# Retention and attention of a hybrid backbone: row loads in four slots, pool scale folded into the pool weights, norm and gate in one operation per head, attention's small buffers moved

## The chip, the cores and the metric

The kernel runs on 8 cores of one Trainium2 chip. Each core does the whole first layer and the keys and values of the second for all tokens, and the attention and the output for its own 256 of the 2048 latent tokens. The metric is the device time of the slowest core in microseconds (us); a comparison takes the median of several runs.

## What is computed

There are two layers, all in float32. The first has a retention mixer (4 heads of 128, chunks of 128 tokens, both directions) beside a pooling mixer (4 groups of 128 channels); the second is differential attention (8 heads, two softmaxes each) over 2304 keys. The parts that the change touches:

```
# first layer (even_mixer), h = modulated rmsnorm(x), T = 2048 tokens + 256 of context
q, k, v, g_r, p, g_p = split(h @ w_in)
o    = retention forward + retention backward          # per head, chunks of 128
ret  = head_layernorm(o) * silu(g_r)                    # (o - mean) * rsqrt(var + eps) * gate
y    = einsum('btgc,gcd->btgd', pooled - p, pool_w)
pool = (y * pool_scale) * silu(g_p)
out  = concatenate([ret, pool]) @ w_out
# second layer (odd_mixer)
a    = softmax(q1 k1) - lam * softmax(q2 k2);  o = rmsnorm(a v) * subln * silu(g)
```

## The kernel before

**Stages.** Each core has five instruction streams (TensorE or PE, VectorE or DVE, ScalarE or ACT, GpSimd or POOL, and SyncE or SP, which issues nearly all DMAs in the order of its code and waits before each for what that DMA needs). The order on every engine is written out by hand; semaphores join them. The work is: projections of the first layer in three passes over 18 token tiles (`qk0`, `vg0`, `pg0`; the products land in DRAM as rows of 1024 numbers: q and k, v and gate, pool and gate), the retention stage (`sp_ret`, `pe_ret`, `dve_ret`, `act_ret`, `pool_ret`), then passes `out0`, `k1`, `v1`, `q1`, `g1`, then attention (`sp_att`, `pe_att`, ...), then `out1`. At the end of a stage the engines meet in a barrier (`stage_end`): each signals that it has drained and waits for the other three compute engines.

**The retention stage** goes through 18 chunks in 20 steps (`a` = 0 to 19, `chunk_runs`). In step `a`, PE turns q and k of chunk `a` (L1847), turns the pool half of `mix` of chunk `a-1` (L1828), pools (L1863, L1865), makes the scores (L1873), the pool product (L1878) and the state update U = k^T v (L1884), then the output `o` of chunk `a-1` in twelve pairs (L1896 with v, L1898 with the forward state, L1899 with the backward state `back_in`), and turns the retention half of `mix` of chunk `a-2` (L1828). fp32 matmuls appear twice each in the trace, so that 4 heads are "x8".

**What is loaded.** Each step loads, through SP, 512 KB of q and k (`qk_in`), 512 KB of pool and gate rows (`pg_in`, with two edges `halo_in`), 256 KB of v and 256 KB of gate (the two halves of `vg_in`, by two different DMAs) and 256 KB of backward state (`back_in`), and stores 512 KB of `mixT` in two halves. All these buffers have two slots. Chunk `a+1`'s v goes into the slot that `o` of chunk `a-1` still reads, so `next_v` waits for that output:

```
def next_v(a, j):
    e.wait_ge(s_f_o, a)              # PE has finished o of chunk a-1
    load_v(a + 1, 1 - j)             # v, 256 KB, L1662
    load_back(a + 1, 1 - j)          # backward state, 256 KB, L1672
```

U of step `a+1` needs that v; `o` of step `a+1` needs that backward state only one U later. The gate half is loaded in the step in which it is used (L1702).

**DVE in a step** (`dve_ret`): sum, mean and centring of `o` of chunk `a-2` (L1754 to L1758), forward state (L1763), decayed q (L1770), variance (L1774), masked scores (L1777), `o_norm` = centred `o` times 1/sqrt(var) (L1780, waits for POOL's L1815, L1817), `mix` = `o_norm` times gate (L1785), and the pool half, `mix` = pool product times `gate_scaled` (L1792). `gate_scaled` is made by POOL in each step (L1812, pool gate times `pool_scale`); POOL also scales k (L1806).

**The start of attention.** Attention's small buffers (`amax`, `nbias`, `sums`, ... `o_gated`) lie behind `probT` (6 KB per partition) in memory, where pass `q1` keeps its turned results `yT_hi`, `yT_lo`. Those are stored to DRAM (L1057) while pass `g1` runs. So DVE, in front of its work on the second tile of pass `g1` (L1410), waits until that store has landed, and sets `o_gated` to zero (`dve_att_early`, L2036).

Of the kernel before, what the change touches and what calls it, by code (L numbers as in the profile page):

```python
# [28 lines left out]
RH = 4  # L29
# [14 lines left out]
Q_SLOTS = 4  # L44
HB = 512
# [97 lines left out]
def build(nc, A, out):  # L143
# [36 lines left out]
    with ctx:  # L180
# [119 lines left out]
        vg_in = sb("vg_in", [P, 2, D], at=ret)  # L300
# [12 lines left out]
        o_norm = sb("o_norm", [P, RH, P], at=ret)  # L313
        mix = sb("mix", [P, KC, P], at=ret)
        gate_scaled = sb("gate_scaled", [P, PG * P], at=ret)
# [18 lines left out]
        probT = sb("probT", [P, 3, 4, P], at=att)  # L334
# [13 lines left out]
        o_gated = sb("o_gated", [P, 2, P], at=att)  # L348
        skip_to(idle_end, att)
# [1088 lines left out]
        def dve_pass(e, p, step=None):  # L1438
# [8 lines left out]
            def body(i, first, last):  # L1447
                for j in range(2):
# [21 lines left out]
                    if p == NP_ - 2 and L == 1:  # L1470
                        dve_att_early(e)
# [96 lines left out]
        s_vr_in = [sem(f"s_vr_in{j}") for j in range(2)]  # L1568
        s_gr_in = [sem(f"s_gr_in{j}") for j in range(2)]
# [7 lines left out]
        s_f_g = sem("s_f_g")  # L1577
# [12 lines left out]
        s_f_on = sem("s_f_on")  # L1590
# [68 lines left out]
        def sp_ret(e):  # L1659

            def load_v(c, j):
                e.dma_start(vg_in[:, j, 0:HB], vg0[c, :, 0:HB]).then_inc(s_vr_in[j], 16)  # L1662

            def next_v(a, j):

                e.wait_ge(s_f_o, a)
                load_v(a + 1, 1 - j)
                load_back(a + 1, 1 - j)
# [15 lines left out]
            def body(a, j, v):  # L1684
# [3 lines left out]
                if a == 1:  # L1688
                    next_v(a, j)
                if has(a, 0, NT - 2):  # L1690
# [4 lines left out]
                    e.wait_ge(s_f_g, a + 1)  # L1695
# [3 lines left out]
                if has(a, 0, NT):  # L1699
                    if has(a, 2, NT):  # L1700
                        e.wait_ge(s_f_mixr, a - 1)
                    e.dma_start(vg_in[:, j, HB:], vg0[a, :, HB:]).then_inc(s_gr_in[j], 16)  # L1702
                if has(a, 2, NT - 1):
                    next_v(a, j)
# [42 lines left out]
        def dve_ret(e):  # L1747
# [3 lines left out]
            def body(a, j, v):  # L1751
# [15 lines left out]
                if has(a, 0, NT):  # L1767
# [3 lines left out]
                    ins.then_inc(s_f_qd, 1)  # L1771
                if has(a, 2, NT + 2):
# [5 lines left out]
                if has(a, 2, NT + 2):  # L1778
                    e.wait_ge(s_f_rs, a - 1)
                    e.tensor_tensor(o_norm[:, :, :], o_cent[:, :, :], heads(head_rstd[:, :]), ALU.mult)\  # L1780
                        .then_inc(s_f_on, 1)
                    e.wait_ge(s_gr_in[j], 8 * (a - j))
                    ge(e, s_f_rTT, a - 2 if has(a, 3, NT + 2) else 0)
                    e.wait_ge(s_f_on, a - 1)
                    e.tensor_tensor(mix[:, 0:RH, :], o_norm[:, :, :],  # L1785
# [631 lines left out]
```

## Time and profile before

| | us |
|---|---|
| median of 3 runs | 1778.47 |
| lowest of them | 1775.51 |
| the profiled execution | 1781.55 |
| its span on the slowest core (core 4), on which the rows are | 1779.5 |
| spans of the 8 cores | 1745.5 to 1779.5 |
| retention stage (core 4, from the trace) | about 672 to 864 |
| start of attention (core 4) | about 1548 |

The rows of the trace are times of core 4 from the start of its span. "Idle before, releaser" says how long an engine stood still before an instruction and what ended that wait. A matmul's end is modelled, so steps are measured from start to start.

### The profile page before, as it was taken

What the parts mean: (1) busy time and instruction counts of PE and PEld (TensorE: products, weight loads), DVE (VectorE), ACT (ScalarE), POOL (GpSimd) and SP (SyncE); (2) the same over time, 40 slices, a digit from 0 to 9 for tenths busy, and PEclk for the clock granted to TensorE, in tenths of its full rate; (3) what the DMA queues carried; (4) which work ended last, traced back from release to release, by engine and by line L of the source; (5) the groups of instructions that cost most, each with busy time, mean ns of one, the idle gap of its engine ahead of it and who ended that gap; (6) DMA issues with size and microseconds to landing.
All of it is one profiled execution on the core that took longest, in us unless ns stands there. A gap on an engine that the chain in (4) does not pass through costs nothing.

```text
span 1779.5 us, 22177 instructions; the slowest of 8 cores (1745.5 to 1779.5 us)
## 1 busy us (share of the span) xinstructions
PE 1710.4 (96%) x8649; PEld 1435.1 (81%) x8649; DVE 891.3 (50%) x1345; ACT 553.7 (31%) x859; POOL 538.0 (30%) x471
## 2 busy tenths in 40 slices
PE   7999999999999997989999999999999999889997
PEld 2788888888788887888888888888888888768886
DVE  5765545665333325787421225565632222479982
ACT  2433312112242112232221233333321112268872
POOL 0433330111122122333133443332321111148863
PEclk8999999999999999998888999999999999989999
DMA  9565557777577758898334454666664445666631
GB/s 295 161 176 175 168 151 220 220 220 215 135 190 187 175 149 257 225 249 257 131 137 166 156 176 131 191 197 194 175 188 122 118 119 151 194 219 237 225 127 48
DMA packets 176089, 321.44 MB, mean 181 GB/s; under 512 B 13297, under 2 KB 95345, under 8 KB 175985
## 3 DMA queue, kind: packets, MB, share of 16 engines
q1 hardware_dynamic: 175410, 317.93, 60.1%
q0 software_dynamic: 576, 2.10, 0.4%
q8 instruction: 69, 1.13, 0.3%
q14 instruction: 34, 0.28, 0.1%
HBM read 214.60 MB, written 105.38 MB: 180 GB/s over the span
## 4 chain that ended last, share of the span: by engine, by line
PE 85%; DMA 6%; DVE 3%; ACT 2%; issue 2%; SPq 1%; POOL 1%; DVEq 0%; ACTq 0%; POOLq 0%
PE ps L1517 68%; DMA vg_in<-vg 4%; PE ps L2143 2%; PE ps L2156 2%; PE ps L1494 2%; PE ps L2144 2%; PE ps L2115 1%; DMA ada<-in_ada_shift 1%; PE ps L618 1%; DVE amax L2255 1%; PE ps L1884 1%; PE ps L1504 1%; PE ps L1899 1%; PE ps L1898 1%; PE ps L1896 1%
## 5 line engine op out<-in xcount | busy, mean ns | idle before, releaser
L1517 PE MATMUL ps<-whi,a_hi 128*128 128x512 f32 x1792 | 566.0, 397 | 1.9 <-DVE a_lo L1377 1.7
L1517 PE MATMUL ps<-wlo,a_hi 128*128 128x512 f32 x1792 | 558.5, 393 | 0.0
L1517 PE MATMUL ps<-whi,a_lo 128*128 128x512 f32 x1792 | 558.2, 393 | 0.0
L1517 PEld LDWEIGHTS ps<-whi,a_lo 128*128 128x128 f32 x1792 | 341.2, 190 | 71.4
L1517 PEld LDWEIGHTS ps<-wlo,a_hi 128*128 128x128 f32 x1792 | 341.2, 190 | 71.3
L1517 PEld LDWEIGHTS ps<-whi,a_hi 128*128 128x128 f32 x1792 | 335.6, 191 | 68.8 <-issue 4.3
L1272 ACT ACTIVATE a_hi<-a_raw 128x1024 fp32r<-128x1024 f32 x112 | 118.3, 1056 | 407.9 <-DVE a_raw L1370 214.0
L1161 POOL TENSOR_TENSOR wlo<-w_raw,whi 128x1024 fp32r<-128x1024 f32 x48 | 119.0, 2479 | 337.9 <-ACT whi L1168 337.9
L1377 DVE TENSOR_TENSOR a_lo<-a_raw,a_hi 128x1024 fp32r<-128x1024 f32 x112 | 160.8, 1436 | 89.5 <-ACT a_hi L1272 89.5
L1406 DVE COPY y_out<-ps 128x512 f32<-128x512 f32 (+1 forms) x54 | 46.9, 869 | 298.2 <-ACT y_out L1285 160.7
L1188 POOL TENSOR_TENSOR y_out<-t_cos,t_sin 128x1024 f32<-128x1024 f32 x38 | 95.0, 2500 | 232.2 <-DVE t_sin L1398 232.2
L1370 DVE TENSOR_SCALAR a_raw<-ps,scale,shift 128x128 f32<-128x128 f32 x272 | 89.8, 403 | 40.8 <-PE ps L1494 40.7
L1285 ACT ACTIVATE y_out<-ps 128x512 f32<-128x512 f32 x36 | 21.5, 597 | 284.9 <-PE ps L1517 284.9
L1427 DVE SCALAR_TENSOR_TENSOR t_sin<-ps,rstd,gate_post 128x1024 f32<-128x1024 f32 x19 | 24.4, 1283 | 159.1 <-POOL rstd L1194 159.1
L2255 DVE TENSOR_REDUCE amax<-ps 128x1 f32<-128x512 f32 (+1 forms) x128 | 90.9, 748 | 20.8 <-PE ps L2144 20.1
L2222 ACT ACTIVATE prob<-ps,nbias 128x1024 f32<-128x1024 f32 (+2 forms) x96 | 85.4, 901 | 20.7 <-DVE nbias L2260 20.7
L2143 PE MATMUL ps<-k_st,q_st 128*128 128x512 f32 (+1 forms) x160 | 67.2, 420 | 17.9 <-ACT prob L2222 17.1
L1391 DVE TENSOR_TENSOR t_cos<-ps,rope_in 128x1024 f32<-128x1024 f32 x38 | 46.5, 1224 | 62.5 <-PE ps L1517 60.0
L2156 PE MATMUL ps<-v_in,probT 128*128 128x128 f32 x576 | 71.2, 279 | 0.0
L2156 PEld LDWEIGHTS ps<-v_in,probT 128*128 128x128 f32 x576 | 68.5, 196 | 0.0
L1202 POOL TENSOR_TENSOR y_out<-t_sin,x_in_s 128x1024 f32<-128x1024 f32 (+1 forms) x20 | 58.9, 2947 | 31.3 <-DVE t_sin L1427 28.0
L1293 ACT ACTIVATE t_cos<-ps 128x1024 f32<-128x1024 f32 x20 | 20.5, 1026 | 153.9 <-PE ps L1517 153.9
(198 smaller groups left out, 1947.7 us busy)
## 6 DMA issues: line engine op xcount, KB each, us to landing
a_raw<-hT SPq DMA_DIRECT2D x54, 512.0 KB, 7.0
x_in_s<-in_x_all SPq DMA_DIRECT2D x36, 512.0 KB, 6.0
k_st<-kT SPq DMA_DIRECT2D x16, 1152.0 KB, 10.7
hT<-a_raw SPq DMA_DIRECT2D x34, 512.0 KB, 3.6
w_raw<-in_od_w_in SPq DMA_DIRECT2D x32, 512.0 KB, 6.2
w_raw<-in_ev_w_in SPq DMA_DIRECT2D x20, 512.0 KB, 7.1
qk<-y_out SPq DMA_DIRECT2D x18, 512.0 KB, 5.2
vg<-y_out SPq DMA_DIRECT2D x18, 512.0 KB, 3.9
```

The lines of the kernel that those rows point to most:

```text
L1161: e.tensor_tensor(wlo[p % 2][:, i, :], w_raw[:, w_slot(p, i), :], whi[p % 2][:, i, :], ALU.subtract)\
L1188: e.tensor_tensor(y_out[:, j, :], t_cos[:, :], t_sin[:, :], ALU.add).then_inc(s_y, 1)
L1202: e.tensor_tensor(y_out[:, j, cols], t_sin[:, cols], x_in[:, j, cols], ALU.add).then_inc(s_y, 1)
L1272: e.activation(a_hi[j][:, :, :], a_raw[:, j], ACT.Copy).then_inc(s_hi, 1)
L1370: last = e.tensor_scalar(a_raw[:, j, k, :], xT[:, k, :], scale[:, l, k, stream:stream + 1], shift[:, l, k, stream:stream + 1], ALU.mult, A ...
L1377: e.tensor_tensor(a_lo[j][:, :, :], a_raw[:, j], a_hi[j][:, :, :], ALU.subtract).then_inc(s_split, 1)
L1406: e.tensor_copy(y_out[:, j, 0:w], y[:, 0:w]).then_inc(s_y, 1)
L1517: mm = e.matmul(y_ps[j][:, b, :], a[:, k, :], w[:, k, b * HB:(b + 1) * HB], start=(k == 0 and a is a_hi[j] and w is hi), stop=(k == KC - 1 ...
L2143: e.matmul(out_, q[:, 0, m, :], k[:, m, a:b], start=True, stop=False)
L2156: mm = e.matmul(O_ps, probT[:, PT_SLOT[g], b, :], v_in[:, parity(h), kt, :], start=(kt == 0), stop=(kt == NT - 1))
L2222: e.activation(dst[:, a:b], S_ps[:, a:b], ACT.Exp, bias=nbias[:, j, m:m + 1], accum_out=sums[:, j, m, c:c + 1]).then_inc(s_exp, 1)
L2255: e.tensor_reduce(amax[:, m, c:c + 1], S_ps[:, a:b], AX.X, ALU.max).then_inc(s_mx, 1)
```

## The change

It does four things.

1. `vg_in` has four slots instead of two. Each chunk's v and gate come as one DMA of 512 KB, two steps ahead (`load_vg(a + 2)`), and with its own semaphore for each slot. It is issued after the pool rows of chunk `a+2`, once DVE has used the gate of the chunk whose slot it takes (`s_f_mixr`). `next_back` still waits for `o` of chunk `a-1` and loads the backward state alone, whose buffer keeps two slots.
2. `pool_scale` is multiplied into `pool_w` once, on DVE in step 0; POOL's `gate_scaled` goes, and DVE multiplies the pool product with the gate straight from `pg_in`. So the next load into `pg_in` waits for DVE's product (`s_f_mixp`) and no longer for POOL.
3. `o_norm` goes: for each head one scalar_tensor_tensor makes (centred `o` times 1/sqrt(var)) times gate. On DVE the pool half now comes ahead of the retention half.
4. In attention `probT` is placed behind the small buffers, which now lie where `t_sin` was; only ACT's first write of `probT` waits for the stores of pass `q1`. `dve_att_early` goes; `o_gated` is cleared after the second row of maxima of the first unit.

```diff
-            def load_v(c, j):
-                e.dma_start(vg_in[:, j, 0:HB], vg0[c, :, 0:HB]).then_inc(s_vr_in[j], 16)
-
-            def next_v(a, j):
+            def load_vg(c):
+                e.dma_start(vg_in[:, c % VG_SLOTS, :], vg0[c]).then_inc(s_vg_in[c % VG_SLOTS], 16)
+
+            def next_back(a, j):
 
                 e.wait_ge(s_f_o, a)
-                load_v(a + 1, 1 - j)
                 load_back(a + 1, 1 - j)
...
                     load_qk(e, a + 2, j)
                     e.wait_ge(s_f_dT, a + 1)
-                    e.wait_ge(s_f_g, a + 1)
+                    e.wait_ge(s_f_mixp, a + 1)
                     if a + 2 == NT - 2:
                         sp_stored(e, BACK + 1)
                     load_pg(e, a + 2, j)
-                if has(a, 0, NT):
                     if has(a, 2, NT):
                         e.wait_ge(s_f_mixr, a - 1)
-                    e.dma_start(vg_in[:, j, HB:], vg0[a, :, HB:]).then_inc(s_gr_in[j], 16)
+                    load_vg(a + 2)
...
+                if a == 0:
+                    e.wait_ge(s_rc, 96)
+                    e.tensor_tensor(pool_w[:, :, :], pool_w[:, :, :], pool_scale.rearrange("p (g n) -> p g n", n=P),
+                                    ALU.mult).then_inc(s_f_w, 1)
...
                 if has(a, 0, NT):
                     ge(e, s_f_pTT, a)
-                    e.wait_ge(s_f_g, a + 1)
+                    e.wait_ge(s_pg_in[j], 24 * (a - j) + 48)
                     e.wait_ge(s_f_yp, a + 1)
-                    e.tensor_tensor(mix[:, RH:, :], yp_ps, gate_scaled.rearrange("p (h n) -> p h n", n=P), ALU.mult)\
+                    e.tensor_tensor(mix[:, RH:, :], yp_ps, pg_in[:, j, HB:].rearrange("p (h n) -> p h n", n=P), ALU.mult)\
                         .then_inc(s_f_mixp, 1)
+                if has(a, 2, NT + 2):
+                    ge(e, s_f_rTT, a - 2 if has(a, 3, NT + 2) else 0)
+                    e.wait_ge(s_vg_in[(a - 2) % VG_SLOTS], 16 * ((a - 2) // VG_SLOTS + 1))
+                    e.wait_ge(s_f_rs, a - 1)
+                    for h in range(RH):
+                        ins = e.scalar_tensor_tensor(out=mix[:, h, :], in0=o_cent[:, h, :], scalar=head_rstd[:, h:h + 1],
+                                                     in1=vg_in[:, (a - 2) % VG_SLOTS, HB + h * P:HB + (h + 1) * P],
+                                                     op0=ALU.mult, op1=ALU.mult)
+                    ins.then_inc(s_f_mixr, 1)
...
-        def dve_att_early(e):
-
-            e.wait_ge(s_yst, yT_stored(base(8, keeps_T)))
-            e.memset(o_gated[:, 1, :], 0.0).then_inc(s_rv, 1)
...
+                if x == 0:
+                    e.wait_ge(s_yst, yT_stored(base(8, keeps_T)))
...
+                if u == 0:
+                    e.memset(o_gated[:, 1, :], 0.0).then_inc(s_rv, 1)
```

What SP issues in one step of the retention stage, before (qk_in, pg_in and halo_in for two steps on, then the gate, then v and the backward state once `o` is done, then the two stores):

```order
L1611 DMA qk_in<-qk 128x1024
L1617 DMA pg_in<-pg 128x2x512
L1621 DMA halo_in<-pg 64x128 x2
L1702 DMA vg_in<-vg 128x512
L1662 DMA vg_in<-vg 128x512
L1672 DMA back_in<-back_st 128x512
L1707 DMA mixT<-mixT_s 128x512
```

And in the changed kernel, the same step:

```order
L1607 DMA qk_in<-qk 128x1024
L1613 DMA pg_in<-pg 128x2x512
L1617 DMA halo_in<-pg 64x128 x2
L1658 DMA vg_in<-vg 128x1024
L1667 DMA back_in<-back_st 128x512
L1701 DMA mixT<-mixT_s 128x512
```

One whole-row load stands where the gate's load stood, and nothing stands between it and the backward state's load but the wait for `o`.

What DVE does in one step of the retention stage, before:

```order
L1754 TENSOR_REDUCE head_sum<-ps 128x4
L1756 TENSOR_SCALAR head_mean<-head_sum 128x4
L1758 TENSOR_TENSOR o_cent<-ps,head_mean 128x512
L1763 SCALAR_TENSOR_TENSOR fwd_state<-fwd_state,c_dec,ps 128x128 x4
L1770 TENSOR_TENSOR qT_dec<-qkT,q_dec 128x512 x2
L1774 TENSOR_REDUCE head_var<-o_sq 128x4
L1777 TENSOR_TENSOR sc_masked<-ps,decay_mask 128x512
L1780 TENSOR_TENSOR o_norm<-o_cent,head_rstd 128x512
L1785 TENSOR_TENSOR mix<-o_norm,vg_in 128x512
L1792 TENSOR_TENSOR mix<-ps,gate_scaled 128x512
```

And in the changed kernel:

```order
L1748 TENSOR_REDUCE head_sum<-ps 128x4
L1750 TENSOR_SCALAR head_mean<-head_sum 128x4
L1752 TENSOR_TENSOR o_cent<-ps,head_mean 128x512
L1757 SCALAR_TENSOR_TENSOR fwd_state<-fwd_state,c_dec,ps 128x128 x4
L1764 TENSOR_TENSOR qT_dec<-qkT,q_dec 128x512 x2
L1772 TENSOR_REDUCE head_var<-o_sq 128x4
L1775 TENSOR_TENSOR sc_masked<-ps,decay_mask 128x512
L1780 TENSOR_TENSOR mix<-ps,pg_in 128x512
L1787 SCALAR_TENSOR_TENSOR mix<-o_cent,head_rstd,vg_in 128x128 x4
```

The pool half has moved ahead of the retention half, and two whole-width products have become four of a head each.

What DVE does from the end of pass `q1` to the first maxima of attention, before:

```order
L1377 TENSOR_TENSOR a_lo<-a_raw,a_hi 128x1024
L1435 TENSOR_TENSOR yT_lo<-ps,yT_hi 128x1024
L1410 TENSOR_TENSOR y_out<-t_cos,subln_s 128x1024
L2036 MEMSET o_gated 128x128
L1410 TENSOR_TENSOR y_out<-t_cos,subln_s 128x1024
L2255 TENSOR_REDUCE amax<-ps 128x1 x4
L2260 TENSOR_REDUCE nbias<-amax 128x1
```

And in the changed kernel:

```order
L1377 TENSOR_TENSOR a_lo<-a_raw,a_hi 128x1024
L1435 TENSOR_TENSOR yT_lo<-ps,yT_hi 128x1024
L1410 TENSOR_TENSOR y_out<-t_cos,subln_s 128x1024 x2
L2245 TENSOR_REDUCE amax<-ps 128x1 x4
L2250 TENSOR_REDUCE nbias<-amax 128x1
L2245 TENSOR_REDUCE amax<-ps 128x1 x4
L2250 TENSOR_REDUCE nbias<-amax 128x1
L2270 MEMSET o_gated 128x128
```

The memset and the wait in front of it have left the place between the two tiles of pass `g1`.

## Rows read from the trace of the kernel before

**Rows 1.** The page: the chain that ended last, by line, share of the span

```profile
PE ps L1517 68%; DMA vg_in<-vg 4%; PE ps L2143 2%; PE ps L2156 2%; PE ps L1494 2%; PE ps L2144 2%; PE ps L2115 1%; DMA ada<-in_ada_shift 1%; PE ps L618 1%; DVE amax L2255 1%; PE ps L1884 1%; PE ps L1504 1%; PE ps L1899 1%; PE ps L1898 1%; PE ps L1896 1%
```

**Rows 2.** Stretches: length, busy us (instructions) of each engine, clock, DMA share, GB/s

```profile
core 4: us, PE busy (x) PEld busy (x) DVE busy (x) ACT busy (x) POOL busy (x), PEclk, DMA share, GB/s
692.00:768.00 76.00, 64.68 (x530) 62.19 (x529) 57.49 (x102) 23.08 (x36) 25.73 (x29) 0.96 0.85 241
768.00:845.00 77.00, 69.80 (x559) 67.65 (x558) 62.10 (x109) 24.77 (x39) 27.56 (x32) 0.92 0.91 252
696.00:705.00 9.00, 7.39 (x65) 6.94 (x63) 7.08 (x14) 2.14 (x3) 3.36 (x4) 1.00 0.94 286
```

**Rows 3.** Waits between 692 and 845 us: total, times, longest

```profile
PE ps L1884 <- DMA vg_in<-vg: 17.4, 11, 4.1
```

**Rows 4.** One step in which v had come in time: start, duration, instruction

```profile
785.50 0.60 PE L1828 MATMUL ps<-ident_s,mix 128*128 128x128 f32 x4
790.37 1.06 PE L1884 MATMUL ps<-vg_in,k_scaled 128*128 128x128 f32 x8
791.27 0.39 PE L1896 MATMUL ps<-vg_in,sc_masked 128*128 128x128 f32 x2
794.04 0.63 PE L1828 MATMUL ps<-ident_s,mix 128*128 128x128 f32 x4
791.48 1.04 POOL L1806 TENSOR_TENSOR k_scaled<-qk_in,k_dec 128x512 f32<-128x512 f32 x1
791.54 1.52 DVE L1780 TENSOR_TENSOR o_norm<-o_cent,head_rstd 128x512 f32<-128x512 f32 x1 [0.80 <-POOL head_rstd L1817]
793.20 0.69 DVE L1785 TENSOR_TENSOR mix<-o_norm,vg_in 128x512 f32<-128x512 f32 x1
787.23 1.11 DVE L1763 SCALAR_TENSOR_TENSOR fwd_state<-fwd_state,c_dec,ps 128x128 f32<-128x128 f32 x4
```

**Rows 5.** Four of the eleven waits of PE for v, same columns

```profile
697.60 1.13 PE L1884 MATMUL ps<-vg_in,k_scaled 128*128 128x128 f32 x8 [0.99 <-DMA vg_in<-vg]
711.20 2.05 PE L1884 MATMUL ps<-vg_in,k_scaled 128*128 128x128 f32 x8 [4.09 <-DMA vg_in<-vg]
752.57 1.13 PE L1884 MATMUL ps<-vg_in,k_scaled 128*128 128x128 f32 x8 [0.67 <-DMA vg_in<-vg]
771.25 1.13 PE L1884 MATMUL ps<-vg_in,k_scaled 128*128 128x128 f32 x8 [0.18 <-DMA vg_in<-vg]
```

**Rows 6.** DMA issues 692 to 845 us: count, size, median us from issue to landing

```profile
vg_in<-vg SPq DMA_DIRECT2D x31, 256.0 KB, 5.7
back_in<-back_st SPq DMA_DIRECT2D x15, 256.0 KB, 6.3
```

**Rows 7.** SP's issues at the end of the step of 756 us

```profile
755.28 0.33 SPq L1702 DMA_DIRECT2D vg_in<-vg  x1
756.41 0.33 SPq L1662 DMA_DIRECT2D vg_in<-vg  x1
756.78 0.44 SPq L1672 DMA_DIRECT2D back_in<-back_st  x1
```

**Rows 8.** The start of attention, timeline of DVE, ACT, PE and SP

```profile
1554.05 0.17 DVE L2036 MEMSET o_gated<- 128x128 f32 x1 [14.09 <-DMA qT_lo<-yT_lo]
1554.13 1.16 DVE L1410 TENSOR_TENSOR y_out<-t_cos,subln_s 128x1024 f32<-128x1024 f32 x1
1555.50 2.75 DVE L2255 TENSOR_REDUCE amax<-ps 128x1 f32<-128x512 f32 x4 [0.20 <-DVEq L507]
1548.46 1.02 ACT L1289 ACTIVATE t_cos<-ps 128x1024 f32<-128x1024 f32 x1 [9.85 <-PE ps L1517]
1550.80 0.20 ACT L2323 ACTIVATE exp_start<-zero_col 128x1 f32<-128x1 f32 x1
1559.79 0.80 PE L2143 MATMUL ps<-k_st,q_st 128*128 128x512 f32 x1 [8.83 <-ACT prob L2222]
1562.30 0.89 SPq L1989 DMA_DIRECT2D k_st<-kT  x2
```

More of the change, by code:

```diff
@@ L299, in build @@
         qk_in[1] = sb("qk_in1", [P, D], at=ret)
-        vg_in = sb("vg_in", [P, 2, D], at=ret)
+        vg_in = sb("vg_in", [P, VG_SLOTS, D], at=ret)
         fwd_state = sb("fwd_state", [P, 2, RH, P], at=ret)
@@ L348, in build @@
         o_gated = sb("o_gated", [P, 2, P], at=att)
+        assert nc.sbuf_bytes_remaining >= t_sin_start - 4 * D, "the first unit's numbers are made while the last q is stored"
+        probT = sb("probT", [P, 3, 4, P], at=att)
         skip_to(idle_end, att)
@@ L1567, in build @@
         s_pg_in = [sem(f"s_pg_in{j}") for j in range(2)]
-        s_vr_in = [sem(f"s_vr_in{j}") for j in range(2)]
-        s_gr_in = [sem(f"s_gr_in{j}") for j in range(2)]
+        s_vg_in = [sem(f"s_vg_in{x}") for x in range(VG_SLOTS)]
         s_bs_in = [sem(f"s_bs_in{j}") for j in range(2)]
@@ L1688, in body @@
                 if a == 1:
-                    next_v(a, j)
+                    next_back(a, j)
                 if has(a, 0, NT - 2):
@@ L1777, in body @@
                     e.tensor_tensor(sc_masked[:, j], sc_ps, decay_mask[:, :, :], ALU.mult).then_inc(s_f_scm, 1)
[L1778 to L1785, printed above, removed]
-                                    vg_in[:, j, HB:].rearrange("p (h n) -> p h n", n=P), ALU.mult)\
-                        .then_inc(s_f_mixr, 1)
                 if has(a, 0, NT):
                     ge(e, s_f_pTT, a)
-                    e.wait_ge(s_f_g, a + 1)
+                    e.wait_ge(s_pg_in[j], 24 * (a - j) + 48)
                     e.wait_ge(s_f_yp, a + 1)
-                    e.tensor_tensor(mix[:, RH:, :], yp_ps, gate_scaled.rearrange("p (h n) -> p h n", n=P), ALU.mult)\
+                    e.tensor_tensor(mix[:, RH:, :], yp_ps, pg_in[:, j, HB:].rearrange("p (h n) -> p h n", n=P), ALU.mult)\
                         .then_inc(s_f_mixp, 1)
+                if has(a, 2, NT + 2):
[7 more added lines that the diff above has]
+                    ins.then_inc(s_f_mixr, 1)
                 if a >= NT - 1 and a != NT:
@@ L1881, in body @@
                     e.wait_ge(s_f_k, a + 1)
-                    e.wait_ge(s_vr_in[j], 8 * (a - j) + 16)
+                    e.wait_ge(s_vg_in[a % VG_SLOTS], 16 * (a // VG_SLOTS + 1))
                     for h in range(RH):
-                        mm = e.matmul(U_ps[:, h, :], k_scaled[:, j, h, :], vg_in[:, j, h * P:(h + 1) * P],
+                        mm = e.matmul(U_ps[:, h, :], k_scaled[:, j, h, :], vg_in[:, a % VG_SLOTS, h * P:(h + 1) * P],
                                       start=True, stop=True)
@@ L1895, in body @@
                     for h in range(RH):
-                        e.matmul(o_ps[:, h, :], sc_masked[:, i, h, :], vg_in[:, i, h * P:(h + 1) * P],
+                        e.matmul(o_ps[:, h, :], sc_masked[:, i, h, :], vg_in[:, (a - 1) % VG_SLOTS, h * P:(h + 1) * P],
                                  start=True, stop=False)
```

21 lines of the change are left out of this document (6 added, 15 removed).

## The prediction

> **What bounds the kernel now.** I read the chain of work that ended last first. Two thirds of it are the projections' matmuls, which the change leaves alone; the largest item that is no matmul is the load of `vg_in`, with 4% of the span, some 70 us [rows 1]. That is the time in which the chain ran through these DMAs, not what their removal is worth: PE had other work during most of each one. So the next view is the stage by stretches. In the retention stage PE is busy 64.68 of 76 us and 69.80 of 77 us [rows 2], so 18.5 us of 153 are idle. The list of waits names nearly all of it: 17.4 us in eleven waits at U, each ended by the landing of v [rows 3]. The loop is closed: PE ends `o` (chunk a-1), SP issues v (chunk a+1), it lands 5.7 us later in the median [rows 6], PE makes U and then the next `o`.
>
> How long is a step without that wait? In one where v had come in time PE went from the turn behind one `o` (785.50) to the next (794.04) in 8.54 us; U started 4.87 us and `o` 5.77 us after the first turn [rows 4]. Each DMA of the loop has to fit in front of those two offsets.
>
> The second place is the start of attention. DVE stood still 14.09 us until the last store of pass `q1` had landed, and did the second tile of pass `g1` only then [rows 8]. All engines wait for that tile in the barrier; PE's next matmul but for the first unit's first scores came after 8.83 us of standing still [rows 8].
>
> **Part 1, the load of v.** Issued two steps ahead, v has more than a whole step of 8.54 us beyond its 5.7 us; the wait at U goes. What is late next is the backward state: `next_back` still waits for `o`, its buffer still has two slots, and `o` of the next step needs it. Its landing time, 6.3 us in the median [rows 6], is above the 5.77 us in which PE is ready for it. So the wait moves from U to L1896, where PE has done U (790.37 to 791.27, 0.90 us [rows 4]) in the meantime.
>
> One end: back lands as long after `o` as v does now, since it takes v's place as first issue behind `o` (v at 756.41, back at 756.78 [rows 7]). Then each wait shrinks by 0.90 us or to nothing. Nine of the eleven are longer than 0.90 us (the shortest of them 0.99, the longest 4.09), two are 0.67 and 0.18 [rows 5]: 9 x 0.90 + 0.85 = 8.95 us saved. Other end: back lands where it does now, 0.37 us later issued and 0.6 us slower than v, 0.97 us behind it. Against 0.90 us of U that loses 0.07 us eleven times, 0.8 us. Both are possible because the bytes are the same: the whole row of 512 KB is now ahead of back, as gate and v were. But it is issued where the gate was, 1.1 us ahead of v's place (755.28 against 756.41 [rows 7]), and at 250 GB/s [rows 2] 1.1 us move 0.28 MB, about the extra 256 KB. I take a value nearer to the first end: **5.5 us saved**, ends -0.8 and 8.95.
>
> **Part 2, the pool scale.** The one product of 512 columns on DVE in step 0 costs about 0.7 us (L1785 has that size [rows 4]) and lies in front of the first masked scores, while the stage's first loads are still coming; taken as 0, at most 0.7. POOL loses 18 products; POOL is busy 53 of 153 us here [rows 2] and its product was not on the path. The load into `pg_in` now stands on SP behind DVE's pool half, which is due about when the masked scores and the pool product are done, some 0.8 us later than its issue now. It is needed one and a half steps on, so 0; but SP's order puts the whole-row load and then back behind it.
>
> **Part 3, norm and gate on DVE.** Before: `o_norm` 1.52 us and `mix` 0.69 us, after 0.80 us of waiting for POOL's 1/sqrt [rows 4]. After: the pool half fills that wait, and four products of one head each take about what the four of the forward state take, 1.11 us [rows 4]. `o_norm` took 0.83 us more than the equally large L1785; it began 0.06 us after POOL's `k_scaled` of 1.04 us (791.54 and 791.48 [rows 4]). That meeting stays, since both still wait for the same 1/sqrt, so I count 1.11 + 0.83 = 1.94 us: the retention half ends about 793.5 in the step of rows 4, 0.5 us ahead of the end of `o`. DVE's step gets shorter by some 1 us, but DVE isn't what PE waits for: 0 in time. The end of this product matters in another way: SP's whole-row load waits for it, and back's issue is queued behind that.
>
> The Trainium skill (SBUF — State Buffer, "Who interferes with whom") has it that a DVE instruction with two SBUF inputs and a GpSimd one that reads SBUF exclude each other for the whole instruction, whoever starts first. The 0.83 us agree with it; by it only the first of the four products would stand behind `k_scaled`, which is the figure used, and not each of them, which is the slow rival below.
>
> **Part 4, the start of attention.** Without the wait the second tile of `g1` runs once ACT's silu is there, 1548.46 + 1.02 us [rows 8], so until about 1550.7. Then the barrier waits for the next late one, ACT's table load and `exp_start`, done 1551.0 [rows 8]. So the maxima start at about 1551.3 and not at 1555.50 [rows 8]: **4.2 us saved**. Behind it the first units are a chain of DVE, ACT and PE, so this passes to the end, if the loads hold. The tightest is the second head's k, issued 1562.30 [rows 8] whatever DVE does; it has to be there for the third unit, which moves up by 4.2 us while the load doesn't. I count no loss; if the load had less in hand than that, part of the 4.2 is given back, and I put the bound at half of it, 2 us. Low end of the saving 2, high end 5 (the shorter standstill of PE). The memset, 0.17 us [rows 8], lies beside PE's scores.
>
> **Sum.** 5.5 + 4.2 = 9.7 us from the profiled 1781.55 gives 1771.9; that execution is 3.1 us above the median of the runs, so 1778.5 - 9.7 = **1769**. With both ends, -0.8 + 2 = 1 and 8.95 + 5 = 14 us: 1764 to 1777.
>
> **Rivals.**
>
> *The wait goes altogether* (steps of 8.54 us). Then all 17.4 us come back, and with them some of the slow clock: the granted clock of 0.96 and 0.92 [rows 2] is 3.0 + 6.2 = 9.2 us lost, and one stretch of it is seen right behind the longest wait, where U took 2.05 us and not 1.13 [rows 5]. 1778.5 - 4.2 - 17.4 = 1757, with the clock's 9.2 us 1748. For it: v's landing at times beats 4.87 us (rows 4's step), so back's could. Against it: a step moves 512 + 512 + 64 + 512 + 256 + 512 KB = 2.42 MB, in 8.54 us 284 GB/s on average, and the stage now runs at 241 and 252 with the DMA engines 0.85 and 0.91 busy; only short stretches reach 286 [rows 2]. Chance 0.17.
>
> The Trainium skill (TensorE: Matmul & The Clock Gate, "HAM oscillation — how this bites in real kernels") says that a burst behind a long wait for DMA starts at the low clock. By that rule the 9.2 us would follow the waits, which is the 1748 of this rival; the 2.05 us agree, but the shorter waits of rows 5 were followed by 1.13 us.
>
> *The DMA side is the bound.* Back comes as late as now, the stage gains nothing: 1778.5 - 4.2 + 0.8 = 1775. The DMA shares of rows 2 speak for it; against it, the extra 256 KB ahead of back have been on their way for 1.1 us by then [rows 7]. Chance 0.20.
>
> *Slower: back's issue slips behind `o`.* SP issues it behind the whole-row load, which waits for DVE's four products. If POOL or DVE's own gaps hold up each of the four by 0.83 us, they end 1.11 + 3.3 us after 791.54, at 796, 2 us behind the end of `o`; back is issued 2.3 us late, where it is 0.6 us late now, and 1.7 us in each of 16 steps are 27 us: 1778.5 + 27 - 4.2 = 1801. It decides from the point where the products end more than 0.3 us behind `o`; 1 us behind gives about 1785. Against it: one `k_scaled` per step. Chance 0.08.
>
> *The change at attention does nothing*, because another engine is late in the barrier: 1778.5 - 5.5 = 1773. I see none, 0.05.
>
> **How the numbers follow.** Forecast (1764 to 1774, likeliest 1769) 0.50, wait gone 0.17, DMA bound 0.20, slower 0.08, attention nothing 0.05. The range of 8 in 10 takes in the forecast, 1775 and 1773, and the wait-gone case down to about 1751: **1751 to 1782**. The bound of 2% is 35.6 us, about what a measurement of this kernel can tell from no change: below 1743 needs more than everything priced here (0.03); above 1814 needs the slow rival twice over or something unseen (0.02); within, 0.95.
>
> **What the changed profile would show.** Part 1: no wait of PE at U for `vg_in`; waits in front of L1896's counterpart for `back_in`, fewer than 11 us in all; DMA rate up to about 255 to 260 GB/s. If no wait is left, the first rival; if back takes over the full 17 us, the second; if back's issue trails the end of `o` by more than 0.4 us, the third. Part 3: the four products end ahead of `o`, the first of them long. Part 4: no wait of DVE for the stores, maxima within 2.5 us of the silu's end. The prediction fails if the granted clock changes on the slowest core, since 1% of clock is worth more than everything here.

## The result, and the profile of the changed kernel

| | before | changed |
|---|---|---|
| median, first comparison (10 runs each) | 1775.12 us | 1753.79 us |
| ratio to before, 95% interval | | 0.9872 [0.983, 0.9914] |
| the same pair again (e5) | 1771.26 | 1755.66; 0.993 [0.9895, 0.9966] |
| and again (e11) | 1766.36 | 1747.19; 0.9878 [0.984, 0.9916] |

The change makes the kernel faster by 0.3 to 1.7% (the three intervals taken together), in the mean by 19 us (the mean of the three ratios is 0.9893, of 1771 us). The forecast was 9.7 us. In some executions the cores of one half of the chip run at a lower clock throughout; the ratios leave these out, the medians don't (that of e3 below is high for it), and the first profile of the changed kernel has two such cores, so the rows below are those of its second profile, on core 3, the slowest (span 1749.2 us, cores 1726.6 to 1749.2).

The page, the chain that ended last (answers to [rows 1]):

```profile
PE ps L1515 67%; DMA mixT<-mixT_s 7%; PE ps L2131 2%; PE ps L2144 2%; PE ps L2132 2%; PE ps L2103 2%; PE ps L1492 2%; DMA ada<-in_ada_shift 1%; PE ps L618 1%; PE ps L1502 1%; ACT prob L2212 1%; PE ps L921 1%; DMA back_st<-x_sq 1%; DMA w_raw<-in_od_w_in 1%; ACT mixT_s L1735 1%
```

The load of `vg_in` is gone from the chain. In its place stands a store, that of the turned mix (`mixT_s`), which the prediction doesn't mention. The retention stage by stretches and its list of waits, same core (answers to [rows 2, 3]):

```profile
core 3: us, PE busy (x) PEld busy (x) DVE busy (x) ACT busy (x) POOL busy (x), PEclk, DMA share, GB/s
692.00:768.00 76.00, 67.53 (x565) 66.04 (x565) 54.27 (x120) 22.47 (x37) 17.14 (x23) 0.96 0.90 251
768.00:845.00 77.00, 66.02 (x559) 63.72 (x557) 55.89 (x123) 26.07 (x41) 16.73 (x23) 0.98 0.91 238
```

```profile
POOL head_var L1807 <- DVE head_var L1772: 114.2, 15, 9.0
ACT mixT_s L1735 <- DMA mixT<-mixT_s: 76.8, 12, 7.9
PEld ps L1820 <- ACT mixT_s L1735: 22.3, 12, 3.6
PE ps L1820 <- ACT mixT_s L1735: 19.5, 12, 3.3
```

On this core PE waits as long as before (core 3 of the kernel before: 19.5 us in twelve waits for v, core 4 17.4 us), but at another place: in front of its turn of the pool half (L1820), for ACT, and ACT waits for the store. Neither `vg_in` nor `back_in` is in the list. One turn of that loop and the next, in the timeline, with the other rows left out:

```profile
744.60 0.39 PE L1892 MATMUL ps<-back_in,qT_dec 128*128 128x128 f32 x2
746.83 0.60 PE L1820 MATMUL ps<-ident_s,mix 128*128 128x128 f32 x4
747.62 0.48 SPq L1667 DMA_DIRECT2D back_in<-back_st  x1
749.01 0.60 ACT L1735 ACTIVATE mixT_s<-ps 128x512 f32<-128x512 f32 x1 [6.38 <-DMA mixT<-mixT_s]
749.64 0.32 SPq L1701 DMA_DIRECT2D mixT<-mixT_s  x1
749.66 0.66 PE L1820 MATMUL ps<-ident_s,mix 128*128 128x128 f32 x4 [1.36 <-ACT mixT_s L1735]
...
754.53 0.39 PE L1892 MATMUL ps<-back_in,qT_dec 128*128 128x128 f32 x2
...
756.76 0.60 PE L1820 MATMUL ps<-ident_s,mix 128*128 128x128 f32 x4
756.95 0.33 SPq L1667 DMA_DIRECT2D back_in<-back_st  x1
...
759.22 0.60 ACT L1735 ACTIVATE mixT_s<-ps 128x512 f32<-128x512 f32 x1 [6.66 <-DMA mixT<-mixT_s]
759.85 0.32 SPq L1701 DMA_DIRECT2D mixT<-mixT_s  x1
759.87 0.66 PE L1820 MATMUL ps<-ident_s,mix 128*128 128x128 f32 x4 [1.64 <-ACT mixT_s L1735]
...
764.74 0.39 PE L1892 MATMUL ps<-back_in,qT_dec 128*128 128x128 f32 x2
```

`mixT_s` has one slot. ACT copies the turned retention half into it (749.01), SP stores it (749.64), and the next step's copy has to wait until that store has landed (759.22). The loop closes without PE: landing 9.58 us plus 0.63 us for the copy are the step, 10.21 us. PE had turned the next half at 756.76 and stood still at its following turn. Before, the same loop had room: the store landed in 6.2 us in the median, plus 0.6 us is well under a step of 8.54 us [rows 4], and ACT's copy was waiting for PE and not for the store. Before, core 4:

```profile
757.54 0.32 SPq L1707 DMA_DIRECT2D mixT<-mixT_s  x1
766.74 0.60 ACT L1741 ACTIVATE mixT_s<-ps 128x512 f32<-128x512 f32 x1 [6.27 <-PE ps L1828]
```

```profile
mixT<-mixT_s SPq DMA_DIRECT2D x29, 256.0 KB, 6.2
```

In the changed kernel all landings are longer (answers to [rows 6]):

```profile
mixT<-mixT_s SPq DMA_DIRECT2D x31, 256.0 KB, 8.2
...
vg_in<-vg SPq DMA_DIRECT2D x14, 512.0 KB, 9.1
back_in<-back_st SPq DMA_DIRECT2D x15, 256.0 KB, 9.1
```

8.2 + 0.6 us is more than a step of 8.54 us. This median is over both halves. The half that closes the loop, the retention half, lands later than the pool half: `mixT_s` to `mixT` at L1701, same core and stretch, and L1707 before, on core 4:

```profile
DMA to landing us min/median/max: 2.0/9.3/11.3
```

```profile
DMA to landing us min/median/max: 3.9/7.1/9.8
```

9.3 + 0.6 us are the mean step of this core, 9.9 us (167.7 us from the first to the eighteenth sum of heads, 17 steps). The loads could lengthen unpunished, the store could not.

The start of attention, timeline of DVE, ACT and PE (answers to [rows 8]):

```profile
1522.37 1.02 ACT L1289 ACTIVATE t_cos<-ps 128x1024 f32<-128x1024 f32 x1 [9.79 <-PE ps L1515]
...
1523.49 1.23 DVE L1410 TENSOR_TENSOR y_out<-t_cos,subln_s 128x1024 f32<-128x1024 f32 x1 [9.37 <-ACT t_cos L1289]
...
1524.70 0.20 ACT L2315 ACTIVATE exp_start<-zero_col 128x1 f32<-128x1 f32 x1
1524.96 2.75 DVE L2245 TENSOR_REDUCE amax<-ps 128x1 f32<-128x512 f32 x4 [0.24 <-ACTq L507]
...
1529.25 0.79 PE L2131 MATMUL ps<-k_st,q_st 128*128 128x512 f32 x1 [4.39 <-ACT prob L2212]
```

DVE now waits for ACT's silu alone, and the maxima start 1.57 us behind the silu's end (1523.39), 6.0 us before (1549.48 to 1555.50 [rows 8]). PE stands still 4.39 us where it stood 8.83.

### The profile page after: what moved, and what is told of

Same layout as the page of the kernel before. It is cut to its first block, busy times and chain, and to the rows that moved or that the text cites. A ratio compares the mean times of both kernels' runs of the same rounds, so it can differ in the third digit from the quotient of the medians.

```text
span 1774.8 us, 22162 instructions; the slowest of 8 cores (1732.6 to 1774.8 us)
## 1 busy us (share of the span) xinstructions
PE 1703.3 (96%) x8649; PEld 1428.8 (81%) x8649; DVE 880.3 (50%) x1382; ACT 553.7 (31%) x859; POOL 514.6 (29%) x453
## 4 chain that ended last, share of the span: by engine, by line
PE 84%; DMA 9%; ACT 2%; DVE 2%; SPq 1%; issue 1%; POOL 1%; ACTq 0%; DVEq 0%; POOLq 0%
PE ps L1515 68%; DMA mixT<-mixT_s 6%; PE ps L2131 2%; PE ps L2144 2%; PE ps L2132 2%; PE ps L1492 2%; PE ps L2103 2%; DMA ada<-in_ada_shift 1%; PE ps L618 1%; PE ps L1502 1%; ACT prob L2212 1%; PE ps L921 1%; DVE amax L2245 1%; DMA back_st<-x_sq 1%; DMA a_raw<-hT 0%
## 5 line engine op out<-in xcount | busy, mean ns | idle before, releaser
L1377 DVE TENSOR_TENSOR a_lo<-a_raw,a_hi 128x1024 fp32r<-128x1024 f32 x112 | 160.2, 1430 | 92.7 <-ACT a_hi L1272 92.7
L2245 DVE TENSOR_REDUCE amax<-ps 128x1 f32<-128x512 f32 (+1 forms) x128 | 91.1, 749 | 21.3 <-PE ps L2132 20.4
L2131 PE MATMUL ps<-k_st,q_st 128*128 128x512 f32 (+1 forms) x160 | 67.7, 423 | 13.5 <-ACT prob L2212 12.6
L911 POOL TENSOR_TENSOR x_n<-x_in_s,k_dec 128x512 f32<-128x512 f32 x17 | 18.4, 1080 | 160.6 <-DMA x_in_s<-vg 160.6
## 6 DMA issues: line engine op xcount, KB each, us to landing
k_st<-kT SPq DMA_DIRECT2D x16, 1152.0 KB, 12.6
```

The costliest lines, as they stand in the source:

```text
L1377: e.tensor_tensor(a_lo[j][:, :, :], a_raw[:, j], a_hi[j][:, :, :], ALU.subtract).then_inc(s_split, 1)
L2131: e.matmul(out_, q[:, 0, m, :], k[:, m, a:b], start=True, stop=False)
L2245: e.tensor_reduce(amax[:, m, c:c + 1], S_ps[:, a:b], AX.X, ALU.max).then_inc(s_mx, 1)
```

## The experiments

One table for all of them, since a single core is a poor witness here: on the cores of the kernel before, PE waited between 11.8 and 19.5 us for v. Each number is the mean over the 8 cores of the profiled execution. "Stage" runs from the first sum of heads (L1748 of the changed kernel) to the eighteenth, 17 steps; "idle" is PE not busy in it, "slow clock" its length times one minus the granted clock, which is read to two decimals. The two overlap where PE stands idle at the lower clock. "To the maxima" runs from the last `yT_hi` of pass `q1` to the first `amax`.

| kernel | median | ratio [95%] | stage | idle | slow clock | to the maxima |
|---|---|---|---|---|---|---|
| before | 1778.47 | 1 | 167.9 | 18.9 | 6.8 | 18.3 |
| e1, part 4 alone | 1764.82 | 0.9951 [0.991, 0.9992] | 170.0 | 19.2 | 8.8 | 14.6 |
| e2, parts 1 to 3 | 1760.28 | 0.9929 [0.9893, 0.9964] | 160.2 | 15.5 | 4.2 | 18.3 |
| e6, part 1 alone | 1751.41 | 0.9914 [0.988, 0.9948] | 156.3 | 12.8 | 0.4 | 18.0 |
| e7, parts 2 and 3 alone | 1771.16 | 1.0003 [0.997, 1.0036] | 171.4 | 21.3 | 9.1 | 17.9 |
| changed, first profile | 1753.79 | 0.9872 [0.983, 0.9914] | 159.1 | 15.1 | 3.3 | 13.8 |
| changed, again (e5) | 1755.66 | 0.993 [0.9895, 0.9966] | 155.3 | 12.2 | 2.6 | 14.2 |
| changed, again (e11) | 1747.19 | 0.9878 [0.984, 0.9916] | 152.2 | 9.8 | 1.8 | 13.9 |
| e3, changed, back later | 1762.8 | 0.9835 [0.9769, 0.9902] | 155.6 | 12.5 | 2.2 | 13.9 |
| e4, changed, `mixT_s` in two slots | 1738.23 | 0.9825 [0.9771, 0.9879] | 142.5 | 2.4 | 0.0 | 14.4 |
| e9, e4 again | 1733.26 | 0.9835 [0.9791, 0.9879] | 143.7 | 3.4 | 0.0 | 14.5 |
| e10, e4, back later | 1734.09 | 0.9806 [0.9766, 0.9846] | 144.3 | 3.7 | 0.2 | 14.7 |
| e8, before, `mixT_s` in two slots | 1765.36 | 0.9984 [0.9955, 1.0013] | 168.7 | 19.7 | 5.9 | 17.8 |

Ratios are each to the kernel before in runs on the same chip (its median there: 1771.31 us for e1 to e4, 1771.26 for e5 to e8, 1766.36 for e9 to e11), so medians from different chips compare less well than ratios do.

**e1, part 4 alone.** The edit is the placing of `probT` behind the small buffers, the wait moved to ACT, and the memset moved:

```diff
-            e.wait_ge(s_yst, yT_stored(base(8, keeps_T)))
-            e.memset(o_gated[:, 1, :], 0.0).then_inc(s_rv, 1)
+                if x == 0:
+                    e.wait_ge(s_yst, yT_stored(base(8, keeps_T)))
```

> The kernel before with part 4 alone (attention's small buffers moved, no wait of DVE for the stores of pass q1). Both theories of the retention stage say the same here: 4.2 to 4.5 us less (the time from ACT's last turned tile of pass q1 to the first maxima falls from 18.3 to 13.9 us on the mean of the cores, as in the changed kernel's trace), so about -4.4 us. Rival: the shorter standstill also changes what comes later (the clock, the loads of k and v); then the saving is clearly more, 10 us or so, and it would hold a large part of the 23 us that the whole change measured.

The maxima start 3.7 us sooner than before, and the rest of attention keeps its length in all kernels (146.4 to 147.3 us from 30 us behind the first maxima to the last). The ratio is 8.7 us with an interval from 1 to 16, which can't tell my 4.4 us from the rival's 10; the trace can, for neither the stage nor the rest of attention is shorter in it. So part 4 is a gain of about 4 us.

**e2, parts 1 to 3.** The changed kernel with attention as before (`dve_att_early` and the old order of the buffers kept):

```diff
+            e.wait_ge(s_yst, yT_stored(base(8, keeps_T)))
+            e.memset(o_gated[:, 1, :], 0.0).then_inc(s_rv, 1)
```

> The changed kernel with attention's buffers and the wait of DVE as before, so parts 1 to 3 alone. If the retention stage is worth what the two traces show from the first to the last centring of an output, 168.0 us against 159.1 us on the mean of the cores, it gives -9 us. Rival: the cores that end last gain more than the mean, because a wait of PE for v is followed by slow clock there (cores 4 and 5 of the kernel before lost 18 us in the pass behind the stage); then -15 to -20 us on the slowest core.

The stage is 7.7 us shorter than before, the start of attention is as before. The ratio is 12.6 us, between my 9 and the rival's 15 to 20, and its interval (6 to 19 us) takes in both. The product of the ratios of e1 and e2 is 0.988, that of the whole change: the parts add up.

**e3, the backward state issued later.** In the changed kernel `next_back` is issued a good 4 us later, behind the store of the next step's pool half:

```diff
                     e.dma_start(mixT[a - 1][:, RH:, :], mixT_s[:, RH:, :]).then_inc(s_f_pst, 16)
+                if has(a, 3, NT):
+                    next_back(a - 1, 1 - j)
...
-                if has(a, 2, NT - 1):
-                    next_back(a, j)
```

> The changed kernel with the backward state's load issued one place later on SP, behind the next step's store of the pool half, some 4 us later. The prediction's reading (the o of the next step needs this load within 5.77 us) says that each of 16 steps gets about 4 us longer, +50 us and more. The other reading, which I now hold (the load is for chunk a+1, whose o stands in step a+2, so there is a whole step of 8.5 us more in hand): within 3 us of the changed kernel, and no wait of PE for back_in; a landing of 8.2 to 8.9 us and 4.2 us of delay are 13 us against 14.3 us in hand, so now and then a wait of a microsecond may show.

Nothing is lost: the stage is within the spread of the three measurements of the changed kernel. Two cores show one wait for `back_in` each, of 0.7 and 1.0 us. By my forecast back was the load that PE waits for, and 4 us of delay in each of 16 steps would have been 60 us. The load lands sooner for being issued later (6.3 us, mean over the cores of their medians, against 8.0 to 8.7 in the changed kernel), so it arrives some 2 us later and not 4; even that would have been 30 us. That theory falls here.

**e4, `mixT_s` in two slots.** In the changed kernel:

```diff
-        mixT_s = sb("mixT_s", [P, KC, P], at=ret)
+        mixT_s = sb("mixT_s", [P, 2, KC, P], at=ret)
...
-                    ge(e, s_f_rst, 16 * (a - 2) if has(a, 3, NT + 2) else 0)
+                    ge(e, s_f_rst[j], OLD + 16 * ((a - 2) // 2))
...
-                    e.activation(mixT_s[:, 0:RH, :], fT_ps, ACT.Copy).then_inc(s_f_rTs, 1)
+                    e.activation(mixT_s[:, j, 0:RH, :], fT_ps, ACT.Copy).then_inc(s_f_rTs, 1)
```

> The changed kernel with mixT_s in two slots, so that ACT's copy of a turned half no longer waits for the store of the same half one step before. Theory: this store (landing 6.3 to 7.5 us in the median, 8 to 10 us where it is on the chain) is what took the place of v's load; then PE's waits at the turn of the pool half (5.4 to 15 us a core) go, steps come to 8.5 to 8.7 us, and the kernel is 5 to 12 us faster than the changed one. Rival: the DMA side as a whole is the bound (share 0.87 to 0.97); then the time moves to other loads (qk_in, halo_in, vg_in) and the kernel is within 3 us of the changed one.

The stage falls to 142.5 us, 8.38 us a step, a little below the 8.5 to 8.7 that I expected; the ratio is 0.0047 below that of the changed kernel's first comparison, 8 us and inside my 5 to 12. The waits of ACT and PE, and the stretches, core 4 of e4:

```profile
ACT mixT_s L1735 <- PE ps L1820: 78.6, 16, 5.2
...
PE ps L1855 <- DMA halo_in<-pg: 1.7, 1, 1.7
PE ps L1820 <- ACT mixT_s L1735: 0.9, 2, 0.7
```

```profile
692.00:768.00 76.00, 74.92 (x655) 73.42 (x656) 64.45 (x141) 27.31 (x43) 19.97 (x27) 1.00 0.97 297
768.00:830.00 62.00, 61.02 (x533) 59.41 (x532) 53.43 (x117) 25.00 (x39) 14.52 (x20) 1.00 0.87 266
```

ACT waits for PE again and no longer for the store, PE is busy 74.92 of 76 us, and the clock is full. The same stretch moves 297 GB/s where the changed kernel moves 251, so the DMA side wasn't what held it.

**e5, the changed kernel again**, on another chip, as the measure for e6 to e8.

> The changed kernel once more, on one chip with the three below. Theory (waits plus clock): the slowest core gains 20 us and more (0.985 to 0.989), of which 9 us are the stage, 4 us the start of attention, and the rest clock that is no longer lost in the stage and in the pass behind it. Rival: the 23 us of the first measurement were partly luck of its runs; then the ratio comes out at 0.992, which is the 13 us that the two profiles show.

The stage gives the same picture. The ratio missed what I expected, 0.985 to 0.989, and came out at the rival's figure (0.992); its interval overlaps that of the first comparison. Its profile is the one shown above.

**e6, part 1 alone.** The kernel before with four slots and whole-row loads, and everything else of it kept:

```diff
-            def load_v(c, j):
-                e.dma_start(vg_in[:, j, 0:HB], vg0[c, :, 0:HB]).then_inc(s_vr_in[j], 16)
+            def load_vg(c):
+                e.dma_start(vg_in[:, c % VG_SLOTS, :], vg0[c]).then_inc(s_vg_in[c % VG_SLOTS], 16)
```

> The kernel before with part 1 alone (four slots, whole rows two steps ahead; POOL's gate_scaled and DVE's two products stay). If the v wait was the cost and the mixT store is what is left, this is worth as much as parts 1 to 3 together: -10 to -14 us against the kernel before, stage of 159 to 161 us. Rival: DVE's step of 8.71 us with the slow o_norm, which stands behind every issue of SP that waits for it, becomes the bound, and it is 3 us or more behind parts 1 to 3.

Part 1 alone gives as much in the stage as parts 1 to 3 together (156.3 us, the changed kernel 152.2 to 159.1; I expected 159 to 161), so the rival's loss of 3 us or more isn't there. Its reason is, on most cores: it isn't the store alone that holds the stage here. All waits of PE in the stage, core 2 of e6, the slowest:

```profile
PE ps L1826 <- ACT mixT_s L1739: 8.2, 4, 2.8
PE ps L1826 <- DVE mix L1783: 4.8, 9, 0.6
PE ps L1861 <- DMA halo_in<-pg: 0.8, 1, 0.8
PE ps L1871 <- ACT qkT L1722: 0.2, 1, 0.2
```

The second row is one that no core of the changed kernel shows: PE's turn of the retention half waits for the end of DVE's product with the gate (L1783), since `o_norm` and that product stand one behind the other in front of it. On cores 2 and 3 it is the smaller of the two waits. On the other six it is the larger, 7.2 to 8.3 us in twelve or thirteen steps, against 0.7 to 2.1 us at the store's place. Core 4, 692 to 840 us:

```profile
DVE o_norm L1778 <- POOL head_rstd L1815: 14.3, 17, 1.4
...
PE ps L1826 <- DVE mix L1783: 7.9, 13, 0.7
...
PE ps L1826 <- ACT mixT_s L1739: 1.8, 2, 1.1
```

DVE waits there for nothing but POOL's 1/sqrt, and its own chain of work is the step: 9.1 us in the mean of these six cores (155.1 us for 17 steps). So with part 1 alone DVE is the bound on six cores and the store on two. Parts 2 and 3 shorten DVE's step, and the stage isn't shorter for it, because in the changed kernel the store lands later (retention half, mean over the cores of their medians: 6.2 us before, 6.7 in e6, 7.6 to 8.1 in the changed kernel) and holds it at about the same length. That DVE is the bound is read from the waits; no run changes it alone.

**e7, parts 2 and 3 alone.**

```diff
-                    e.tensor_tensor(gate_scaled[:, :], pg_in[:, j, HB:], pool_scale[:, :], ALU.mult).then_inc(s_f_g, 1)
...
+                    for h in range(RH):
+                        ins = e.scalar_tensor_tensor(out=mix[:, h, :], in0=o_cent[:, h, :], scalar=head_rstd[:, h:h + 1],
```

> The kernel before with parts 2 and 3 alone (scale in the weights, one operation per head, the pool half first; v and gate in two slots as before). DVE and POOL were not waited for, so the v wait stays and the time is that of the kernel before, 0 to -2 us; the stage stays at 166 to 169 us. Rival: v's issue was at times late because SP stood behind DVE's product; then -3 to -5 us.

Nothing: 1.0003, and PE waits for v as ever. The PE waits of its slowest core, 5, and one step's four products on DVE:

```profile
PE ps L1883 <- DMA vg_in<-vg: 21.7, 9, 5.1
```

```profile
742.36 1.81 DVE L1793 SCALAR_TENSOR_TENSOR mix<-o_cent,head_rstd,vg_in 128x128 f32<-128x128 f32 x4 [0.28 <-POOL head_rstd L1815]
```

**e8, two slots for `mixT_s` in the kernel before.** The edit of e4 on the old kernel.

> The kernel before with mixT_s alone in two slots. If v's wait alone held the steps there and the store had time in hand (landing 5.3 to 5.9 us against some 8 us), nothing moves: within 3 us of the kernel before, stage 166 to 169 us. Rival: the store was a second bound before the change already, or the extra slot eases the DMA side; then 5 us or more less, and the gain of the four-slot mixT buffer isn't one that part 1 opened.

Nothing either (0.9984). PE's only wait on its slowest core, 7, is the old one:

```profile
PE ps L1884 <- DMA vg_in<-vg: 20.0, 11, 4.5
```

The two loops stand one behind the other. Opening the store's alone is worth 0, v's alone 13 us of stage, both together 26 (means of the runs of each kind; the 26 with parts 2 and 3 in place).

**e9, e10 and e11, on one chip.** e9 is e4 again, e10 is e4 with the edit of e3, e11 the changed kernel for the third time.

> The changed kernel with a second slot for the turned mix (mixT_s), measured once more, beside the changed kernel on the same chip. My theory (the stage of the changed kernel waits for the store of mixT, and without that wait TensorE itself sets its steps, 8.38 us each): stage of 17 steps 142 to 145 us as the mean of the cores, ratio to the kernel before 0.978 to 0.984, some 12 us below the changed kernel of the same call. Rival (the first measurement of it, 0.9825, was luck of clock and chip): ratio 0.986 or above, and within 5 us of the changed kernel.

> The same with two slots for mixT_s, and the backward state issued some 4 us later, behind the store of the next step's pool half. It asks how much the load of the backward state has in hand once a step takes 8.38 us. My reading of the loop: it is issued behind the output of chunk a-1 and used by the output of chunk a+1, so it has about two steps less the delay and its landing time: 16.8 - 4 - 8.5, some 4 us, and the ratio stays within 0.003 of the kernel with its issue in the old place. Rival (the loads land later at the higher rate, 10 us and more): waits for back_in appear in front of the output's matmuls, and the stage grows by 5 us or more, ratio up by 0.003 to 0.01.

> The changed kernel once more, on the same chip as the two others, to settle its size: the two ratios so far are 0.987 and 0.993. My theory: their middle, 0.990 (17 us), made of 4 us at the start of attention and 10 to 13 in the retention stage. Rival (only the fast clock of the first chip gave the larger figure): 0.993 or above.

e9: 1733.26 us against 1747.19 for e11 on the same chip, 13.9 us by the medians, 7.6 by the ratios (0.9835 and 0.9878), where I expected some 12. The ratio itself is inside what I expected; the intervals of the two ratios overlap, while the stages (143.7 against 152.2, 8.5 us) are clearly apart. e10 stays where e9 is, at 8.5 us a step: `back_in` appears among the waits of three cores, with 2.3 us at most, so that here the load has hardly anything left in hand where it lands last. Again it lands sooner for being issued later, 6.4 us against 9.0 in e9 (means over the cores of their medians). On its slowest core, core 0:

```profile
PE ps L1889 <- DMA back_in<-back_st: 2.0, 2, 1.6
```

e11's 0.9878 is between the other two and a little better than the 0.990 that I gave as the middle.

## Why the prediction was right or wrong

**The sign and the range held, the size did not**: 1769 forecast as a gain of 9.7 us, and about 19 found. That the range held is in part luck: 1753.79 us is 3 us above its lower end, which I had drawn for the rival in which the wait goes altogether, and that isn't what happened. Step by step, in the order of the prediction.

**Part 1, the wait at U goes: right. "`o` of the next step needs it": wrong, and this is the step that failed.** `load_back(a + 1)` is issued behind `o` of chunk a-1, and the chunk that it carries is used by `o` of chunk a+1. That output is made in step a+2, not in the next one. The timeline above shows it: `o` of chunk a-1 began about 744, back was issued at 747.62, `o` of chunk a (754.53) doesn't touch it, and L1892 uses it from 764.74. That is 17.1 us for a landing of 9.1 us (median). By the forecast's reading a landing of 9.1 us against 5.77 would have been a wait of some 3 us in every step; the list of waits has none. So the whole working with 5.77 and 6.3 us compared the landing with an offset that it never had to meet, and my sentence on it ahead of the prediction ("needs that backward state only one U later") is the same slip. e3 and e10 show it from outside: with the issue 4 us later the stage stays as long as it was. Writing down for each buffer which step issues a chunk, and which step's instruction first reads that same chunk, would have caught it.

**What took the place of the wait was missed.** The prediction said what is late next, as it must, but went through the loads only. The next was a store. Ahead of the prediction I wrote that all these buffers have two slots; `mixT_s` has one. The list of waits of before had no such row, because the loop had 8.54 - 6.2 - 0.6 = 1.7 us in hand (0.8 us by the retention half's own median on core 4, 7.1 us). It is closed by landing times that went up from 6.2 to 8.2 us (retention half 7.1 to 9.3). That the loads land later too (back 6.3 to 9.1 us, the forecast of no change in them also failed) does no harm, since nobody waits for them.

**The size of part 1: 5.5 us forecast, 13 found.** Mean stage of the four kernels without part 1 (before, e1, e7, e8): 169.5 us; of the six with it and one slot of `mixT_s` (e2, e3, e5, e6, e11 and the first profile): 156.5. Of the 13.0 us, 6.8 are PE's idle time (19.8 to 13.0), and PE is busy 6.2 us less for the same work, of which the slow clock (7.7 to 2.4) accounts for 5.2. So the waits shrank by about as much as forecast, by accident, since they belong to another loop, and I had left the clock out of the likeliest case. In the rival "the wait goes altogether" it stood as 9.2 us for full speed. e4 is that rival's stage, one buffer later: 8.38 us a step against the 8.54 I read from [rows 4], no slow clock, 25 us less than before.

Over these kernels the lost clock goes with the waits: 7.7 us lost at 19.8 us of idle, 2.4 at 13.0, 0.0 to 0.2 at 2.4 to 3.7. It isn't the sum of the idle time alone that counts: e6 loses 0.4 us at 12.8 us of idle, and on its six cores where no wait in the stage is longer than 1.4 us it loses none, while e5 loses 2.6 at 12.2, with waits of up to 3.3 us. Nor is all of it due to waits: cores 6 and 7 of e1 lose 21 and 16 us at 16 and 15 us of idle. Without these two and the cores of lowest clock of the kernel before and of the first profile (4 and 5 in both) the clock's share is 4.0 us and the idle time's 7.5. The Trainium skill (TensorE: Matmul & The Clock Gate, "HAM oscillation — how this bites in real kernels") has bursts behind a long wait for DMA start at the low clock. The table and e6's short waits agree with it, and a price for a removed wait should have carried its share of the clock.

**"The DMA side is the bound" (0.20): false.** 297 GB/s in e4, against 251 with waits. My sum of 2.42 MB in a step as 284 GB/s was right (e4's two stretches together move 283), and I took one short stretch of before (286 [rows 2]) for a ceiling that it isn't. The rate of 255 to 260 GB/s that I gave as a sign didn't come either: 251 and 238.

**Part 2: 0, as forecast.** **Part 3: 0, as forecast**, and the four products took 1.81 us against 1.94. The Trainium skill (SBUF — State Buffer, "Who interferes with whom") has DVE and GpSimd exclude each other when a DVE instruction has two SBUF inputs and the GpSimd one reads SBUF. The trace agrees: only one of the four stood behind `k_scaled`, and they took 0.70 us more than the 1.11 us of four undisturbed ones [rows 4]. The slow rival needed all four to be held up, and that happened in no step of the changed kernel's three profiles. Its sign was no good: back was issued 0.8 and 0.2 us behind PE's turn that follows `o` in the two steps above (747.62 and 746.83, 756.95 and 756.76), 0.6 us before, and nobody waits for back. The 0 of part 3 holds for part 3 alone (e7) and beside part 1 with one slot of `mixT_s` (e2 and e6). With the store out of the way it should be worth more: an estimate from the six cores of e6 that DVE holds at 155.1 us of stage, against 142.5 to 144.3 in e4, e9 and e10, is some 11 to 13 us. It wasn't tried; `o_norm` and `gate_scaled`, which parts 2 and 3 do away with, are as large together as the second slot of `mixT_s` (4 KB per partition).

**Part 4: 4.2 us forecast.** Mean from the last `yT_hi` to the maxima 18.1 us in the five kernels without it and 14.3 in the eight with it, 3.8 us. No wait of PE for the k load shows behind it.

**What stays open.** 13.0 us of stage and 3.8 at attention are 16.8 of the 19 us, and something goes the other way: passes `k1` to `q1` take 434.1 to 434.6 us in the four kernels without part 1, and 435.0 to 438.0 in the six with one slot of `mixT_s` and part 1: some 2 us of the gain are given back there. On core 2 of the first profile, the worst, PE waits 2.6 us once for `a_lo`. No experiment was made on it; e4, e9 and e10 (434.0 to 434.9) don't have it. The traced sum is then 14.8 us, in the mean of the cores, and the three ratios of the slowest core are 12 to 23 us. Why the landings lengthen by 2 us on a core that moves hardly more bytes per us than before (251 and 238 against 241 and 252 GB/s) isn't shown either: more loads under way at once is my guess. The earlier load of v and gate alone isn't enough: back lands in 5.8 us before, 6.7 in e6 and 8.0 to 8.7 in the changed kernel (means over the cores of their medians). And the waits are spread unevenly over the cores, which may be why the three ratios of the changed kernel differ (PE waits at L1820 are 2.4 us on one core of e5 and 19.5 on another).

## What to carry to other kernels

Before pricing a wait that goes, list every buffer of the loop, stores as well as loads, with the step that fills it, the step that first needs that chunk, and what it has in hand at the new step time with landings some 2 to 3 us longer than now: the one with the least in hand is what comes next, even if it has no row among the waits. Set each engine's own work per step beside it: in e6 DVE's 9.1 us are longer than PE's 8.4. A long wait of TensorE can cost its clock too, here 4 to 5 us on top of 7 to 8. Where a removed wait gives less than the whole of it, look in the new profile for the buffer that has closed the loop: here 4 KB per partition more turned 13 us of stage into 26, and were worth nothing before the change (e8).

## What the runs showed of the hardware

Landing times of DMAs on one queue are not a property of their size: the same 256 KB store landed in 6.2 us (median) before, 8.2 in the changed kernel and 7.8 in e4, which moved 297 GB/s; 256 KB of backward state took 6.3, 9.1 and 8.7 us:

```profile
mixT<-mixT_s SPq DMA_DIRECT2D x33, 256.0 KB, 7.8
...
back_in<-back_st SPq DMA_DIRECT2D x15, 256.0 KB, 8.7
```

When a transfer is issued shows in that number: the same load of backward state, issued some 4 us later in the step, landed 2.6 us sooner (e10 against e9, 6.4 and 9.0 us). And one core moved 297 GB/s over 76 us while all eight ran the same stage, 11 GB/s more than in the 9 us of the kernel before that I had taken for its upper end [rows 2].
